# Sequence-length symmetry folded ahead of the z projection, with a host-transposed x

### Which function is being tuned?

```python
def fourier_mix(z, w_f, b_f):
    zg = z.reshape(bsz, s, N_GROUPS_B, GROUP_DIM_B).astype(jnp.float32)
    f = jnp.fft.fftn(zg, axes=(1, 3), norm="ortho").real.astype(z.dtype)
    y = jnp.einsum('bsgc,gce->bsge', f, w_f) + b_f

h = rms_norm(x, pre_g)                      # x: 32 x 2048 x 1024, float32
u_a, v_a, g_a, z_b, g_b = split(h @ w_in)   # each 512 wide
a = spatial_gating(gelu(u_a), gelu(v_a), w_s, b_s, ln_g, ln_b) * silu(g_a)
b = fourier_mix(z_b, w_f, b_f) * silu(g_b)
y = concat([a, b]) @ w_out
x = x + rms_norm(y, post_g)
```

### What does the change do?

The host hands over x in a token order that puts token s beside token 2048-s, and a second, transposed copy xT. The transposes on TensorE are gone: x is still loaded and squared, the row factors go to a DRAM scratch and come back broadcast over the partitions, and one VectorE multiplication turns xT into H. A `fold` step forms he = H(s)+H(-s) and ho = H(s)-H(-s). The channel transform is multiplied into the z weights once at the start (WZ). z is projected from he into 65 columns of each group and from ho into 63; it is evaluated for half the tokens, split into odd ones (zO), multiples of four (zA) and the rest (zB), with the token 1024 by itself (zN). The sequence transform has five tiles for each batch element (A2, A0, AO), which stand between the other projections of the fourth block; stage B is one 512-column matmul for each of its 16 outputs. All 8 PSUM banks serve matmul groups. The output rows have two `ot` buffers instead of four, and the host puts the output's tokens back in order.

The diff, cut to its core:

```diff
+    def z(n):
+        return [("zO", n)] + ([("zA", n // 2), ("zB", n // 2)] if n % 2 else [])
+
+    def dft(b):
+        def tile(i):
+            return [("A2", 5 * b + i), ("A0", 5 * b + i), ("AO", 5 * b + i)]
+
+        def out(g, qs):
+            return [("B", 16 * b + 4 * g + q) for q in qs]
+        return tile, out
+
+    def before_next(n):
+
+        m = n + 1
+        if m >= N:
+            return {}
+        at = {0: [("x", 4 * m)], 2: [("x", 4 * m + 1)], 4: [("x", 4 * m + 2)], 6: [("x", 4 * m + 3)], 8: [("rw", m)],
+              10: [("h", 4 * m)], 12: [("h", 4 * m + 1)], 14: [("h", 4 * m + 2)], 16: [("h", 4 * m + 3)]}
+        if m % 4:
+            at[18] = [("fold", m)]
+        return at
...
+    for j in range(4):
+        yield ("x", j)
+    yield ("win", 0)
+    yield ("rw", 0)
+    yield from four("h", 0)
+    yield ("win", 1)
+    yield from four("u", 0)
+    for j in range(4):
+        yield ("x", 4 + j)
+    yield ("rw", 1)
+    yield from four("h", 1)
+    yield from four("v", 0)
+    yield ("win", 2)
+    yield from four("u", 1)
+    yield ("win", 3)
+    yield from four("v", 1)
+    yield ("wz_ld", 0)
+    yield ("late", 0)
+    yield from four("gb", 0)
...
+        yield ("WZ", k)
+    yield ("fold", 0)
+    yield from z(0)
+    yield ("fold", 1)
+    yield from run(four("gate", 0) + four("ga", 1) + z(1) + four("gate", 1),
...
+            else:
+                tile, out = dft(b)
+                gb, u, v, ga, gate = (four(k, n) for k in ("gb", "u", "v", "ga", "gate"))
+                tasks = z(n) + [("zN", b)] + gb[0:2] + tile(0) + gb[2:4] + tile(1) + u[0:2] + tile(2) + u[2:4] + out(0, (0, 1)) + v[0:1] + out(0, (2, 3))
+                tasks += v[1:2] + out(1, (0, 1)) + v[2:3] + out(1, (2, 3)) + v[3:4] + tile(3) + ga[0:2] + tile(4) + ga[2:4]
+                tasks += out(2, (0, 1)) + gate[0:2] + out(2, (2, 3)) + gate[2:4] + out(3, (0, 1, 2, 3))
+                at = {2 * i: v_ for i, v_ in at.items()}
+            yield from run(tasks, at)
...
+                if kind == "x":
+                    b, i = divmod(o, 16)
+                    s, _ = x_slot(o)
+                    d = h.dma_start(out=x_in[s], in_=x_h[b, i * 128:(i + 1) * 128, :])
+                    if o >= 3:
+                        d._wait_ge(sq_done, o - 2 if o < 8 else o)
+                    d.then_inc(ld_x[s], 16)
+                elif kind == "rw":
+                    if o >= 1:
+                        h.wait_ge(h_done, 4 * o)
+                    h.dma_start(out=rb[:], in_=rs_h[o:o + 1, :].broadcast_to([128, 512]))._wait_ge(st_rs, 16 * (o + 1)).then_inc(ld_rb, 16)
+                elif kind == "h":
+                    n, i = divmod(o, 4)
+                    d = h.dma_start(out=xt[i][:], in_=xT_h[n, :, 2 * i:2 * i + 2, :])
+                    if n >= 1:
+                        d._wait_ge(h_done, o - 3)
+                    d.then_inc(ld_xt[i], 16)
...
+                elif kind in ("zO", "zA", "zB"):
+                    pz = pM[bank[kind, o, 0]][:].rearrange("p (g c) -> p g c", g=4)
+                    bank_free(kind, o)
+                    if o == 0 and kind == "zO":
+                        h.wait_ge(wz_done, 8)
+
+                    if kind == "zO":
+                        cols_ = slice(256 * (o % 2) + 1, 256 * (o % 2) + 256, 2)
+                    else:
+                        cols_ = slice(0 if kind == "zA" else 2, 512, 4)
+                    for part, f in ((slice(63, 128), he), (slice(0, 63), ho)):
+                        for k in range(8):
+                            m = h.matmul(pz[:, :, part], lhsT=f[:, k, cols_], rhs=wiz[:, k, :, part], start=k == 0, stop=k == 7)
+                            if k == 0 and f is he:
+                                m._wait_ge(fold_done, 2 * o + 2 if kind == "zO" else 4 * o + 4)
+                    m.then_inc(mm[kind], 1)
+                elif kind == "zN":
+
+                    pz = pM[bank[kind, o, 0]][:].rearrange("p (g c) -> p g c", g=4)
+                    bank_free(kind, o)
+                    for k in range(8):
+                        m = h.matmul(pz[:, :, 63:128], lhsT=H[1][:, k, 385:513], rhs=wiz[:, k, :, 63:128], start=k == 0, stop=k == 7)
+                    m.then_inc(mm["zN"], 1)
...
+                    if i == 0 and kind == "A2":
+                        h.wait_ge(zN_done, b + 1)
+                        h.wait_ge(zO_done, 4 * b + 4)
+                        h.wait_ge(zA_done, 2 * b + 2)
+                        h.wait_ge(zB_done, 2 * b + 2)
+                    if kind == "AO":
+                        for t in range(4):
+                            m = h.matmul(pm[rows, :], lhsT=zt[:, t, hh, cs], rhs=(sinO if sine else cosO)[:, t, :], start=t == 0, stop=t == 3)
+                    else:
+
+                        twos = (kind == "A2") != sine
+                        t0, mat = (6, sinB if sine else cosB) if twos else (4, sinA if sine else cosA)
+                        last = not twos and not sine
+                        for t in range(2):
+                            m = h.matmul(pm[rows, 0:KE], lhsT=zt[:, t0 + t, hh, cs], rhs=mat[:, t, 0:KE], start=t == 0, stop=t == 1 and not last)
+                        if last:
+                            m = h.matmul(pm[rows, 0:KE], lhsT=zN[:, hh, cs], rhs=alt, start=False, stop=True)
+                    m.then_inc(mm[kind], 1)
...
-                    out = pM[bank[kind, o, 0]]
-                    h.wait_ge(ga_act, 16 * b + 4 * g + 4)
-                    for n, (idx, slot) in enumerate(BSPEC[q]):
-                        m = h.matmul(out[:, 0:NJ], lhsT=WB[:, g, idx, :], rhs=vnG[:, g % 2 * 8 + slot, 0:NJ], start=n == 0, stop=n == 3)
-                        if n == 0:
-                            m._wait_ge(ga_dve, 32 * b + 8 * g + 8)
-                    for n, (idx, slot) in enumerate(BSPEC_UP[q]):
-                        m = h.matmul(out[:, NJ:512], lhsT=WB[:, g, idx, :], rhs=vnG[:, g % 2 * 8 + slot, 255:0:-1], start=n == 0, stop=n == 3)
+                    if q == 0 and g % 2 == 0:
+                        h.wait_ge(ld_nyq, 64 * (b + 1))
+                        h.wait_ge(t5_done, 5 * b + (3 if g == 0 else 5))
+
+                    w, rhs = ((0, T[:, g, 0, 0:512]), (1, T[:, g, 0, 1:513]), (1, T[:, g, 1, 512:0:-1]), (0, T[:, g, 1, 511::-1]))[q]
+                    m = h.matmul(pM[bank[kind, o, 0]][:], lhsT=WB[:, g, w, :], rhs=rhs, start=True, stop=True)
+                    m._wait_ge(t_done, t_count(5 * b + (2 if g < 2 else 4)))
...
-                    if i % 4 == 0:
-                        h.wait_ge(gate_done, 16 * b + 4 * (i // 4) + 4)
+                    if i == 0:
+                        h.wait_ge(gate_done, 16 * b + 16)
...
+                elif kind == "h":
+                    n, i = divmod(o, 4)
+                    if i == 0:
...
+                    out = H[n % 2][:, 2 * i:2 * i + 2, :].rearrange("p k (a c) -> p k a c", a=2)[:, :, :, 0:256]
+                    in0 = xt[i][:].rearrange("p k (a c) -> p k a c", a=2)
+                    in1 = rb[:].rearrange("p (a c) -> p a c", a=2).unsqueeze(1).broadcast_to([128, 2, 2, 256])
+                    h.tensor_tensor(out=out, in0=in0, in1=in1, op=ALU.mult)._wait_ge(ld_xt[i], 16 * (n + 1)).then_inc(h_done, 1)
+                elif kind == "fold":
...
+                    if b >= 1 and blk == 0:
+                        for s in range(4):
+                            h.wait_ge(st_out[s], 64 * b)
+                    fs = slice(256 * (o % 2), 256 * (o % 2) + 256)
+                    h.wait_ge(h_done, 4 * o + 4)
+                    h.tensor_tensor(out=he[:, :, fs], in0=Hn[:, :, 0:256], in1=Hn[:, :, 256:512], op=ALU.add)._wait_ge(carry_done, o + 1).then_inc(fold_done, 1)
+                    h.tensor_tensor(out=ho[:, :, fs], in0=Hn[:, :, 0:256], in1=Hn[:, :, 256:512], op=ALU.subtract).then_inc(fold_done, 1)
...
+                    h.wait_ge(e2_done, o + 1)
+                    rows = slice(0, 4 if o % 5 == 0 else 128)
+                    h.tensor_tensor(out=E[o % 2][rows, 0:KE], in0=pm[rows, 0:KE], in1=E2[o % 2][rows, 0:KE], op=ALU.add)._wait_ge(mm["A0"], o + 1).then_inc(ev_done, 1)
+                    h.tensor_tensor(out=E[o % 2][rows, 512:256:-1], in0=pm[rows, 0:256], in1=E2[o % 2][rows, 0:256], op=ALU.subtract).then_inc(ev_done, 1)
+                elif kind == "AO":
+                    b, i = divmod(o, 5)
...
+                        pr = int(TILES[i][3:])
+                        if TILES[i][:3] == "cos":
+
+                            for g, ps in ((2 * pr, slice(0, 64)), (2 * pr + 1, slice(64, 128))):
+                                h.tensor_tensor(out=T[ps, g, 0, 0:512], in0=pm[ps, :], in1=Eo[ps, 0:512], op=ALU.add).then_inc(t_done, 1)
+                                h.tensor_tensor(out=T[ps, g, 1, 0:512], in0=Eo[ps, 0:512], in1=pm[ps, :], op=ALU.subtract).then_inc(t_done, 1)
+                        else:
+
+                            for g, ps in ((2 * pr + 1, slice(0, 63)), (2 * pr, slice(64, 127))):
```

(211 more changed lines are left out.)

573 lines of the change are left out of this document (297 added, 276 removed), and 6 rows, old and new, of tables (BSPEC, BSPEC_UP).

### Where does the old version spend its time?

One profiled execution on the slowest core, in us unless ns is written; L12 is line 12 of the kernel. 1 busy time (PEld: TensorE's weight loads), 2 busy tenths in 40 slices (PEclk: granted clock), 3 DMA queues, 4 the chain that ended last, 5 costly groups with the idle time before them and its releaser, 6 DMA issues.

```text
span 1051.3 us, 15488 instructions; the slowest of 8 cores (1041.9 to 1051.3 us)
## 1 busy us (share of the span) xinstructions
PE 951.5 (91%) x5309; PEld 511.7 (49%) x5394; DVE 495.8 (47%) x813; ACT 468.2 (45%) x877; POOL 274.4 (26%) x584
## 2 busy tenths in 40 slices
PE   2359979989999999989999999998999999998994
PEld 2124434458444544448444444547544444447541
DVE  1452322537674334437675325327675325227674
ACT  2323556641336556551235656551235555541231
POOL 1111322220343222320343222230243223220242
PEclk8669989989999999999999999999999999998997
DMA  6850343210694112110595111110496120000386
GB/s 192 260 187 21 89 172 120 83 40 12 225 299 167 60 41 80 41 41 2 195 297 192 59 60 61 61 41 1 161 296 225 44 78 21 1 1 2 128 274 239
DMA packets 36220, 120.02 MB, mean 114 GB/s; under 512 B 4656, under 2 KB 4784, under 8 KB 36016
## 3 DMA queue, kind: packets, MB, share of 16 engines
q1 hardware_dynamic: 26928, 85.46, 26.3%
q0 software_dynamic: 9216, 33.56, 8.0%
HBM read 85.45 MB, written 33.55 MB: 113 GB/s over the span
## 4 chain that ended last, share of the span: by engine, by line
PE 81%; DVE 7%; issue 5%; DMA 5%; POOL 1%; ACT 1%; SPq 1%; ACTq 0%; DVEq 0%; POOLq 0%
PE p_pM L346 50%; PE p_pM L402 21%; PE p_pM L372 5%; DMA s_guT<-w_in 3%; PE p_pT L327 2%; DVE p_pM L534 2%; DMA s_sgbT<-w_in 1%; PE p_pM L384 1%; PE p_pM L388 1%; DVE s_sgbT L561 1%; DVE s_guT L538 1%; DVE s_vnG L553 1%; DVE s_vnG L554 1%; DMA s_xbuf<-x 0%; POOL s_stt L594 0%
## 5 line engine op out<-in xcount | busy, mean ns | idle before, releaser
L346 PE MATMUL p_pM<-s_hT,s_wi 128*128 128x512 bf16 x1504 | 338.8, 379 | 1.7
L346 PE MATMUL p_pM<-s_wi,s_hT 128*128 128x512 bf16 x995 | 229.8, 387 | 18.1 <-DVE s_guT L538 8.6
L346 PEld LDWEIGHTS p_pM<-s_hT,s_wi 128*128 128x128 bf16 x1536 | 148.5, 98 | 171.1
L346 PEld LDWEIGHTS p_pM<-s_wi,s_hT 128*128 128x128 bf16 x1024 | 107.7, 107 | 128.4 <-ACT s_hT L430 14.8
L485 ACT ACTIVATE s_gv<-p_pM 128x512 f32<-128x512 f32 x128 | 75.2, 593 | 177.9 <-PE p_pM L402 177.9
L534 DVE SCALAR_TENSOR_TENSOR p_pM<-p_pM,s_cols,s_cst 128x512 f32<-128x512 f32 x64 | 48.1, 752 | 194.8 <-PE p_pM L358 194.8
L402 PE MATMUL p_pM<-s_wo,s_sgbT 128*128 128x512 bf16 x504 | 119.9, 379 | 0.4
L402 PE MATMUL p_pM<-s_wo,s_guT 128*128 128x512 bf16 x496 | 119.5, 379 | 0.8
L573 DVE TENSOR_TENSOR s_z_sb<-p_pM,s_postg 128x512 f32<-128x512 f32 x128 | 82.4, 685 | 70.7 <-ACT s_gv L485 70.7
L604 POOL TENSOR_TENSOR s_guT<-s_guT,s_sga 128x512 bf16<-128x512 bf16 x64 | 73.6, 1152 | 160.8 <-ACT s_sga L463 160.8
L509 DVE TENSOR_SCALAR s_xb<-s_xbuf,s_stt 128x1024 bf16<-128x1024 f32 x64 | 48.0, 752 | 118.6 <-POOL s_stt L594 118.6
(11 more groups left out here) (51 smaller groups left out, 848.4 us busy)
## 6 DMA issues: line engine op xcount, KB each, us to landing
s_xbuf<-x SPq DMA_DIRECT2D x64, 512.0 KB, 3.3
s_vnG<-x SPq DMA_DIRECT2D x64, 512.0 KB, 5.6
out<-s_vnG POOLq DMA_DIRECT2D x64, 512.0 KB, 5.6
s_sgbT<-w_in SPq DMA_DIRECT2D x24, 256.0 KB, 5.6
s_guT<-w_in SPq DMA_DIRECT2D x16, 256.0 KB, 5.8
s_xbuf<-w_out SPq DMA_DIRECT2D x8, 512.0 KB, 4.4
s_DA<-da SPq DMA_DIRECT2D x1, 2064.0 KB, 12.4
s_postg<-postg_bc SPq DMA_DIRECT2D x1, 512.0 KB, 13.2
```

The costliest lines, as they stand in the source:

```text
L346: m = h.matmul(out, lhsT=lhsT, rhs=rhs, start=k == 0, stop=k == 7)
```

### How fast was the old version?

| | before |
|---|---|
| time, median of 3 | 1053.92 us (1052.25 to 1054.76) |
| the profiled execution | 1053.23 us; span of its slowest core 1051.3 us |
| TensorE (PE) busy | 951.5 us, 91% of the span, 5309 matmuls |
| VectorE (DVE) busy | 495.8 us, 47% |
| ScalarE (ACT) busy | 468.2 us, 45% |
| GpSimd (POOL) busy | 274.4 us, 26% |
| moved by DMA | 120.02 MB, mean 114 GB/s |
| chain that ended last | PE 81%, DVE 7%, issue 5%, DMA 5% |

### Faster or slower?

The edit cost 41.1% of the run time.

| | before | after |
|---|---|---|
| time, median | 1053.88 us | 1486.93 us |
| span of the profiled core | 1051.3 us | 1485.1 us |
| TensorE busy | 951.5 us | 870.2 us |
| TensorE idle (span less busy) | 99.8 us | 614.9 us |
| first output row of the first batch element | 260 us | 398 us |

The kernel became slower: the ratio is 1.4107, with a 95% interval of 1.408 to 1.4135. TensorE's work shrank by 81 us, and its idle time grew by 515 us.

The account below looks back on a forecast made before the run. The prediction took TensorE to bound the kernel: 1054 - 165 (its work) - 13 (wait before stage A) + 10 (WZ matmuls) + 10 (start) + 20 (first output rows) = 916 us, 8 times in 10 between 880 and 960.

Parts of the forecast that it names:

- so the sum is one of TensorE's work: Whole kernel: TensorE, busy for 91% of the span, sets the time, so savings are counted in its work.
- two trips through DRAM in the one load queue: Start of the kernel, bound by loads: xT besides x, and the row factors' trips, add 10 us.
- 165 us off TensorE's work: Transposes, stage A, stage B and z: 176 us less TensorE work, counted as 165 because busy times of groups overlap.
- 10 us back for the weights of z: Added TensorE work: the float32 matmuls of WZ, about 10 us.
- 44 were forecast: Per batch element, from 176 us in all: transposes 41, stage B 63, stage A 38, z 34.
- 0.151 us a matmul: z: 544 matmuls of about 256 columns at this price, 82 us, 34 saved.
- stage B at 0.226: Stage B: 64 matmuls of 512 columns at 0.226 us each, 14 us instead of 77, 63 saved.
- the 13 us of waits ahead of stage A: TensorE's wait before stage A, 13 us, goes, as the transform stands between projections.
- the last four outputs of stage B: Fourth block: the first output row waits for them on VectorE, 0.74 us each; 5 us a batch element, 20 in all.
- The strongest way to the other side: Fourth block: VectorE's queue makes both engines' times add, 45 us more in each of four, about 1,096 us; slower 0.04.

### Why was the prediction wrong?

The main cause: the changed kernel makes the input of each block's projections, H, and the sums and differences of its tokens that z reads (the fold) at the end of one serial chain: four loads of x through one buffer, four squares, a store of the row factors to DRAM (9.0 us to land), their broadcast load with xT behind it in the same queue (17.8 and 19.7 us), four multiplications and the fold. The chain's first link stands behind this block's z and its last link ahead of the next block's z, so it sets the period of a block: 61 us in the block at 525 us, with 35 us of TensorE's work. TensorE waited 338 us for folds, and 58 us more for PSUM banks that VectorE didn't empty while it stood waiting for xT. With the same work and bytes, and that preparation scheduled one block earlier, the first fell to 108 us, the second went, and the time fell from 1486.9 to 1175.4 us.

1. TensorE bounds the kernel, "so the sum is one of TensorE's work". This step failed. It held for the kernel before, where TensorE was busy for 91%, and was carried over to a kernel in which TensorE is busy for 59%. Its idle time went from 99.8 to 614.9 us. The prediction added up work and took the latency of the new preparation to be hidden beside a block.

2. "[T]he row factors make two trips through DRAM in the one load queue: 10 us more" was counted for the start alone. The mechanism was named, but each of 16 blocks makes the trip, and from the third block on it stands between two z projections. With xT's loads issued ahead of the row factors instead of behind them, and nothing else changed, the kernel took 1374.5 us: 112 us for the queue's order alone, in one run. The start itself was mis-sized too: the first output row came 138 us later than before, and still 98 us later with the earlier preparation.

   The Trainium skill, DMA: Bandwidth & Descriptors, section "Anatomy of one DMA — SWDGE (gpsimd) path", gives about 2.0 us plus bytes/436e3 us for one DMA on GpSimd's path; by it the 2 KB store is an estimate of 2.0 us. This case does not agree: the store of four columns took 9.0 us in the median, and 13.3 beside other loads, and the measurement decides.

3. The prediction took 165 us off TensorE's work and put 10 us back for the weights of z. Right in direction, too large: busy time fell by 81 us where these give 155. In one batch element with the preparation moved earlier, against one of the kernel before, stage A took 9.1 us instead of 16.8, stage B 6.5 instead of 19.6, the transposes nothing instead of 9.8, and z 23.2 instead of about 28.3 (half of the 56.6 us of z and v): 35.7 us together, where 44 were forecast. z was priced at 0.151 us a matmul and took 22.1/128 = 0.173; stage B at 0.226 and took 6.5/16 = 0.41. Much of this is the granted clock: in that run eight matmuls of z took 1.94 us behind a wait of 5.7 us, at a clock of 0.50 (1.2 GHz), and 1.07 us where TensorE had been busy, at 1.00 (2.4 GHz). Two matmuls of stage B took 1.03 us behind a 6.0 us wait (clock 0.58) and 0.60 us between other matmuls (1.00). The projections kept as they were, the gate and the output rows became 5.8 us slower in that batch element, at a mean granted clock of 0.92 against 0.99; in the changed kernel it was 0.80, with the engine idle ahead of most z. The float32 matmuls of the z weights took 16.9 us instead of the 10 forecast, which had no row behind it. And the 13 us of waits ahead of stage A did not simply go: in the changed kernel 9.3 us are left there, and stage B, which had waited for nothing, waits 38.2 us, nearly all for VectorE's butterflies.

4. The first output row waits for the last four outputs of stage B on VectorE, 5 us a batch element, 20 in all: right, 24.9 us in four. By the prediction's own row four outputs at 0.74 us are 3 us; they took 2.7 in the second batch element of the changed kernel, and nearly all of the rest of the 6.3 us went to steps of the spatial gate ahead of them in VectorE's stream.

5. The strongest way to the other side was VectorE's in-order queue, which would hold banks and inputs until the fourth block takes both engines' times one after the other, 45 us more in each. The side was right and the mechanism only in part: the queue did hold banks, for 58 us in all, but because VectorE stood waiting for xT and not because of its work. It is busy for 39% of the span and waits 472 us for xT, and with the preparation one block earlier the wait for banks was gone. The blocks without any transform tile take 53 to 68 us from fold to fold, so they are held up as well.

What stays open: what of the later start is owed to the bytes (a start with its loads reordered brought 10 of 98 us back), and what of the remaining 42 us of idle TensorE in a batch element of 251 us could be scheduled away.

### What carries over to other kernels?

When a change moves work off the busiest engine, write down the new chain from one block's first use to the next one's, link by link with the landing times of the trace, and compare its length with the block's work; a sum of busy times says nothing of it. Here the result that went out to DRAM and came back had to be started a whole block ahead, and a load that didn't depend on it had to stand ahead of it in the in-order queue. A single buffer between a load and its reader turned four loads into four round trips.

### What did the runs show that was not expected?

A store of 2 KB, four columns of 128 partitions, took 9.0 us to land, more than twice the 3.8 us of a 512 KB load of x. Behind the broadcast row factors, four loads of 512 KB took 19.7 us to land in the median, at a DMA share of 0.28 over the block at 525 us; with these loads issued ahead of the row factors it was 8.2 us. A VectorE addition of two bf16 operands of 128x2048 took 1.23 us, about as long as the 128x1024 multiplication of two float32 operands (1.24 us).
